# A gated-linear-attention trunk: the last two segments projected together and scanned as eight tiles, with feed-forward norms inside the scan

### What is the reference?

```
def _gla_mixer(x, w_in, w_gate_up, b_gate, gn, w_out):      # 4 heads, chunks of 64
    q, k, v, r, gl = split(x @ w_in)                        # 512 | 512 | 1024 | 1024 | 16
    log_a = log_sigmoid(gl @ w_gate_up + b_gate) / 16
    cum = cumsum(log_a within the chunk);  tot = cum[last]
    k_dec = k * exp(tot - cum)
    S = exp(tot) * S + k_dec^T v                            # state after the chunk
    o = q S                                                 # every frame reads it
    o = rmsnorm_per_head(o) * gn * silu(r)
    return o @ w_out

def _conv_ffn(x, w_up, conv_w, w_down):
    g, u = split(x @ w_up)                                  # 2816 each
    return (silu(causal_dwconv(g, conv_w)) * u) @ w_down

x = x + _gla_mixer(rmsnorm(x)); x = x + _conv_ffn(rmsnorm(x))
x = x + _short_conv_mixer(rmsnorm(x)); x = x + _conv_ffn(rmsnorm(x)); return rmsnorm(x)
```

### What was edited?

Segments 2 and 3 are projected by one function, `gla_second`, and scanned by one call of eight steps. Tiles 14 and 15, whose place holds the output gate of segment 1, are loaded and normed within that projection. A norm is split: `norm_a` is its ScalarE half, `norm_b` its VectorE half and the transpose; in the scan the first is placed at the end of a step, the second before the second value projection of the next. Twelve feed-forward norms (tiles 0 to 11) are now in the scan and four among the left-over steps. The output weights are folded before the first scan (`late_wo`), not in its second step. The query weights are the first thing on their queue, some small VectorE work at the start stands later, and the first feed-forward weights go into the place of segment 2's output gate.

```diff
-A_S2, A_HB = 98560, 102656
+A_S2, A_HB = 98560, 112896
+A_SR, A_QT = A_S2, A_S2 + 8192
...
-        self.gla_scan(0, 8)
-        for sg in (2, 3):
-            self.gla_project(sg)
-            self.gla_scan(4 * sg, 4)
+        self.gla_scan(0)
+        self.gla_second()
+        self.gla_scan(8)
...
+        return self.norm_b((self.rstd_tile(i), gname, i), by_pe)
+
+    def norm_a(self, gname, i):
+
+        self.normed.append((self.rstd_tile(i), gname, i))
+
+    def norm_b(self, what, by_pe=False):
+        nc = self.nc
+        s, gname, i = what
...
+    def norms_b(self):
+        while self.normed:
+            self.norm_b(self.normed.pop(0))
...
+                    ring = self.ring0 if p < nb and o == 0 else self.ring
+                    g = ring.load(wup[:, :, (j0 + o) * 128:(j0 + o + p) * 128], 128, [KC, p * 128])
+                    u = ring.load(wup[:, :, DFF + (j0 + o) * 128:DFF + (j0 + o + p) * 128], 128, [KC, p * 128])
...
-        self.dve.op([], [self.bones], lambda: nc.vector.memset(self.onesV[:], 1.0 / DV))
         self.sp.dma(self.X[:, 0, :], xv[0], [], self.bX[0])
         self.load_gamma("a_norm")
+        self.sp.dma(self.X[:, 1, :], xv[1], [], self.bX[1])
         self.sp.dma(self.consts[:], self.consts_d, [], [self.bconst])
-        for i in range(1, 4):
+        for i in range(2, 4):
             self.sp.dma(self.X[:, i, :], xv[i], [], self.bX[i])
-        self.dve.op([self.bconst], [self.bones], lambda: nc.vector.tensor_copy(self.identb[:], self.ident))
...
+        self.pool.dma(self.Wq[:], win[:, :, 0:512], [], self.bWq)
         self.dve.op([], [self.bWGU], lambda: nc.vector.memset(self.WGU[:], 0.0))
         self.pool.dma(self.WGU[0:17, :], self.a_wgu, [], [self.bWGU])
         self.pool.dma(self.Wg[:], win[:, :, 3072:3088], [], [self.bWg])
-        self.pool.dma(self.Wq[:], win[:, :, 0:512], [], self.bWq)
-        self.pool.wait(self.bX[3][0].w)
         self.dve.op([], [self.bGL], lambda: nc.vector.memset(self.GL[:], 0.0))
         self.dve.op([], [self.bGL], lambda: nc.vector.memset(self.GL[0:17, :], 1.0))
+        self.dve.op([], [self.bones], lambda: nc.vector.memset(self.onesV[:], 1.0 / DV))
+        self.dve.op([self.bconst], [self.bones], lambda: nc.vector.tensor_copy(self.identb[:], self.ident))
+        self.pool.wait(self.bX[3][0].w)
...
+            self.load_gamma("f_norm0")
...
+        self.late_wo()
...
-    def gla_project(self, sg):
-
-        g = 4 * sg - 1
-        self.g_gate(sg)
-        self.g_stats(g - 1)
-        self.g_update(g, 0)
-        self.g_softplus(4 * sg)
-        self.g_q(sg, 0)
-        self.g_gated(g - 1)
-        self.g_update(g, 1)
-        self.g_q(sg, 1)
-        self.g_softplus(4 * sg + 1)
-        self.g_out(g - 1)
-        self.g_read(g)
-        self.g_q(sg, 2)
-        self.g_decay(4 * sg)
-        self.g_stats(g)
-        self.g_q(sg, 3)
-        self.g_gated(g)
+    def gla_second(self):
+
+        nc = self.nc
+        self.g_gate(2)
+        self.g_stats(6)
+        self.g_update(7, 0)
+        self.g_softplus(8)
+        self.g_q(2, 0)
+        self.g_gated(6)
+        self.g_update(7, 1)
+        self.g_q(2, 1)
+        self.g_softplus(9)
+        self.g_out(6)
+        self.g_read(7)
+        self.g_q(2, 2)
+        self.g_decay(8)
+        self.g_stats(7)
+        self.g_q(2, 3)
+        self.g_gated(7)
+        self.x_last()
         for j in range(KC):
-            self.g_r(sg, j)
+            self.g_r(2, j)
             if j == 2:
-                self.g_out(g)
-            if j == 4:
-                self.g_decay(4 * sg + 1)
-        if sg == 2:
-            self.x_last()
-
-    def gla_scan(self, g0, n):
-
-
-        norms = {2: [10], 3: [11], 4: [8], 5: [9], 8: [12], 9: [13], 10: [14], 11: [15]}
+                self.g_out(7)
+                self.norm_a("a_norm", 14)
+                self.norm_a("a_norm", 15)
+                self.norms_b()
+                self.g_decay(9)
+        for j in range(HEADS):
+            self.g_q(3, j)
+
+        self.SRs[3], self.bSRs[3] = self.at("gl_sr3", A_WQ, [128, KC, SEG], BF16, KC)
+        for j in range(KC):
+            self.g_r(3, j)
+        XNA, bXNA = self.at("xna", A_XNA, [128, KC, 1024], BF16, 8)
+        self.XN[0] = XNA
+        self.bXN = bXNA + self.bXN[8:]
+
+    def gla_scan(self, g0):
+
+
+        n = 8
+        norms = {g: [("a_norm", 7 + g)] for g in range(1, 7)}
+        for g, ts in ((8, (0,)), (9, (1, 2)), (10, (3,)), (11, (4, 5)), (12, (6,)), (13, (7, 8)), (14, (9, 10)),
+                      (15, (11,))):
+            norms[g] = [("f_norm0", t) for t in ts]
         for g in range(g0, g0 + n):
             i = g - g0
-            if g == 12:
-                XNA, bXNA = self.at("xna", A_XNA, [128, KC, 1024], BF16, 8)
-                self.XN[0] = XNA
-                self.bXN = bXNA + self.bXN[8:]
-            if g == 3:
-                self.g_gate(1)
+            if g % 8 == 3:
+                self.g_gate((g + 1) // 4)
             ahead = 1 <= i < n - 1
             if ahead:
                 self.g_softplus(g + 1)
@@ -915,23 +942,17 @@
                 self.g_gated(g - 2)
             if i >= 1:
                 self.g_update(g - 1, 1)
-            if g >= 12:
-                self.norm_tile("f_norm0", 2 * i)
+            self.norms_b()
             self.g_v(g, 1)
-            for t in norms.get(g, []):
-                self.norm_tile("a_norm", t)
             if ahead:
                 self.g_decay(g + 1)
-            if g == 1:
-                self.late_wo()
             if i >= 2:
                 self.g_out(g - 2)
             if i >= 1:
                 self.g_read(g - 1)
-            if g >= 12:
-                self.norm_tile("f_norm0", 2 * i + 1)
-            if g == 8:
-                self.load_gamma("f_norm0")
+            for what in norms.get(g, []):
+                self.norm_a(*what)
+        self.norms_b()
 
     def gla_end(self):
 
@@ -939,27 +960,33 @@
         t, bufs = self.at("wring", A_RING, [128, NSLOT * 1024], BF16, 1)
         rb = [Buf("ring%d" % i) for i in range(NSLOT)]
         for i in range(4):
-            rb[i].inherit(self.bWq[0])
             rb[4 + i].inherit(self.bWk[0])
         self.ring = Ring(self.pool, NSLOT, t, rb)
+        self.ring.head = 4
+
+        t, bufs = self.at("wfirst", A_SR, [128, 4 * 1024], BF16, 4)
+        self.ring0 = Ring(self.pool, 4, t, bufs)
         self.pairs = (0, 1, 2, 3)
         self.singles = (4, 5)
 
         def n(i):
-            self.norm_tile("f_norm0", i)
+            self.norm_a("f_norm0", i)
         return [lambda: (self.g_stats(g - 1), self.g_update(g, 0)),
-                lambda: (self.g_gated(g - 1), self.g_update(g, 1), n(8)),
-                lambda: (self.g_out(g - 1), self.g_read(g), n(9)),
-                lambda: (self.g_stats(g), n(10)),
-                lambda: (self.g_gated(g), n(11)),
-                lambda: (self.g_out(g), n(12)),
-                lambda: (n(13), n(14)),
-                lambda: n(15)]
+                lambda: (self.g_gated(g - 1), self.g_update(g, 1), n(12)),
+                lambda: (self.norms_b(), self.g_out(g - 1), self.g_read(g), n(13)),
+                lambda: (self.g_stats(g), self.norms_b()),
+                lambda: (self.g_gated(g), n(14)),
+                lambda: (self.g_out(g), self.norms_b()),
+                lambda: n(15),
+                lambda: self.norms_b()]
...
```

More of the change, by code:

```diff
@@ L233, in __init__ @@
         self.nnorm = 0
+        self.normed = []
         self.DEC = nc.alloc_sbuf_tensor("dec", [128, HEADS, T // CH], F32)
@@ L338, in norm_tile @@
     def norm_tile(self, gname, i, by_pe=False):
+        return self.norm_b((self.rstd_tile(i), gname, i), by_pe)
+    def norm_a(self, gname, i):
+        self.normed.append((self.rstd_tile(i), gname, i))
+    def norm_b(self, what, by_pe=False):
         nc = self.nc
+        s, gname, i = what
         g = GNORM[gname] % 2
-        s = self.rstd_tile(i)
         self.dve.op(self.bX[i] + [self.bRST[s], self.bGB[g]], [self.bXTM[s]], lambda: nc.vector.scalar_tensor_tensor(
@@ L415, in scratch @@
             G[s], (bG[s],) = self.at("ffn_g", A_S1 + s * 4128, [128, 2 + 1024], F32)
-            A[s], (bA[s],) = self.at("ffn_a", A_S1 + 8256 if s else A_S2, [128, 1024], F32)
+            A[s], (bA[s],) = self.at("ffn_a", A_S1 + 8256 if s else A_QT, [128, 1024], F32)
         def pump():
@@ L431, in ffn @@
                 j0 = g0 + jj
-                self.ring.align()
+                if not (first and left):
+                    self.ring.align()
                 if l == 0 and j0 == 4:
@@ L440, in ffn @@
                 for p in pieces:
-                    g = self.ring.load(wup[:, :, (j0 + o) * 128:(j0 + o + p) * 128], 128, [KC, p * 128])
-                    u = self.ring.load(wup[:, :, DFF + (j0 + o) * 128:DFF + (j0 + o + p) * 128], 128, [KC, p * 128])
+                    ring = self.ring0 if p < nb and o == 0 else self.ring
```

(9 more changed lines are left out.)

### What does the profiler show before the change?

The page is one execution under the profiler, slowest core; times in us unless marked ns, Lnnn a source line. Parts: engine busy times, 40 slices in busy tenths (PEclk is TensorE's granted clock), DMA queues, the critical chain, the costliest instruction groups (busy, mean ns, idle before and its releaser), DMA issues.

```text
span 1549.2 us, 19807 instructions; the slowest of 8 cores (1541.5 to 1549.2 us)
## 1 busy us (share of the span) xinstructions
PE 1456.9 (94%) x6960; PEld 660.5 (43%) x6960; DVE 808.1 (52%) x992; ACT 662.1 (43%) x1081; POOL 68.4 (4%) x102
## 2 busy tenths in 40 slices
PE   4889998976779999999999999999999999999998
PEld 2444443432334444444444444444444444444443
DVE  2246625254645535554557655567555445545567
ACT  3556655564745204411445433334544024403455
POOL 1000000000010000000000000100010000000000
PEclk9999999998889999999999999999999999999999
DMA  9931002222160311232026633344531222022204
GB/s 199 174 107 24 8 28 42 28 45 51 37 113 15 55 20 22 48 55 41 2 46 102 103 41 42 55 63 80 90 55 17 39 42 48 12 43 42 48 35 183
DMA packets 120336, 89.09 MB, mean 58 GB/s; under 512 B 62495, under 2 KB 107824, under 8 KB 120240
## 3 DMA queue, kind: packets, MB, share of 16 engines
q0 software_dynamic: 54336, 49.34, 21.4%
q1 hardware_dynamic: 65904, 38.50, 10.2%
HBM read 114.09 MB, written 8.39 MB: 79 GB/s over the span
## 4 chain that ended last, share of the span: by engine, by line
PE 87%; ACT 4%; DMA 3%; DVE 3%; issue 2%; POOL 0%; ACTq 0%; DVEq 0%; SPq 0%
PE PS L465 38%; PE PS L394 26%; PE PS L536 10%; PE PS L714 10%; ACT xtm L330 1%; DMA xnb_u<-xtm 1%; DMA wq_u<-a_w_in 1%; DVE gl_s_u L812 1%; PE PS L762 1%; PE PS L769 1%; PE PS L804 1%; DMA consts_sb<-consts 0%; DVE xtm L343 0%; DVE PS L856 0%; DMA X<-a_w_out 0%
## 5 line engine op out<-in xcount | busy, mean ns | idle before, releaser
L465 PE MATMUL PS<-xnb_u,wring_u 128*128 128x512 bf16 x1408 | 307.3, 380 | 12.7 <-DMA xnb_u<-xtm 12.7
L465 PE MATMUL PS<-xna_u,wring_u 128*128 128x512 bf16 x1408 | 309.0, 381 | 7.8 <-DMA xna_u<-xtm 7.8
L394 PE MATMUL PS<-wring_u,ffn_h_u 128*128 128x512 bf16 x1408 | 304.9, 379 | 0.0
L401 DVE TENSOR_TENSOR X<-X,PS 128x512 f32<-128x512 f32 x256 | 173.1, 685 | 156.3 <-PE PS L394 155.9
L478 ACT ACTIVATE ffn_a_u<-PS,vecs_sb 128x1024 f32<-128x1024 f32 x88 | 98.0, 1114 | 292.2 <-PE PS L465 292.2
L465 PEld LDWEIGHTS PS<-xnb_u,wring_u 128*128 128x128 bf16 x1408 | 138.0, 98 | 180.2 <-issue 15.1
L465 PEld LDWEIGHTS PS<-xna_u,wring_u 128*128 128x128 bf16 x1408 | 138.1, 98 | 175.3 <-issue 11.4
L394 PEld LDWEIGHTS PS<-wring_u,ffn_h_u 128*128 128x128 bf16 x1408 | 137.8, 98 | 166.1
L491 ACT ACTIVATE ffn_a_u<-ffn_a_u 128x1024 f32<-128x1024 f32 x88 | 93.0, 1057 | 224.8 <-DVE ffn_a_u L487 224.7
L492 DVE TENSOR_TENSOR ffn_h_u<-ffn_a_u,PS 128x1024 bf16<-128x1024 f32 x88 | 107.5, 1221 | 119.4 <-ACT ffn_a_u L491 112.8
L485 DVE SCALAR_TENSOR_TENSOR ffn_a_u<-ffn_g_u,vecs_sb,ffn_a_u 128x1024 f32<-128x1024 f32 x88 | 113.0, 1285 | 87.2 <-ACT ffn_g_u L484 82.6
(11 more groups left out here) (93 smaller groups left out, 1040.2 us busy)
## 6 DMA issues: line engine op xcount, KB each, us to landing
wring_u<-f_w_up POOLq DMA_DIRECT2D x14, 1024.0 KB, 10.9
wring_u<-f_w_down POOLq DMA_DIRECT2D x44, 256.0 KB, 6.3
X<-x SPq DMA_DIRECT2D x16, 512.0 KB, 10.1
out<-X SPq DMA_DIRECT2D x16, 512.0 KB, 2.6
wring_u<-f_w_up POOLq DMA_DIRECT2D x8, 768.0 KB, 9.4
wring_u<-b_w_in POOLq DMA_DIRECT2D x12, 512.0 KB, 7.7
X<-a_w_out SPq DMA_DIRECT2D x8, 512.0 KB, 11.1
gamma<-gam SPq DMA_DIRECT2D x5, 512.0 KB, 6.9
```

The costliest lines, as they stand in the source:

```text
L394: ins = nc.tensor.matmul(self.PS[:, b, :], Y[:, k, yi * 128:(yi + 1) * 128], w[k].ap[:, n * 512:(n + 1) * 512], start=(k == 0), stop=(k == ...
L401: lambda: nc.vector.tensor_tensor(xs, xs, self.PS[:, b, :], ALU.add))
L465: ins = nc.tensor.matmul(self.PS[:, bank0 + t, :], blk.ap[:, kc, q * 128:(q + 1) * 128], self.xn(kc, hh * 8 + t * 4), start=(kc == 0), sto ...
```

### What were the times without the change?

| what | value |
|---|---|
| time, median of 3 runs | 1561.19 us (1560.36 to 1562.42) |
| the profiled execution's own time | 1550.63 us |
| its span in the trace, slowest core | 1549.2 us (cores: 1541.5 to 1549.2) |
| TensorE matmuls busy | 1456.9 us, 94% |
| VectorE, ScalarE busy | 808.1 us (52%), 662.1 us (43%) |
| chain that ended last | TensorE 87%, ScalarE 4%, DMA 3%, VectorE 3% |
| TensorE busy from 0 to 20, 360 to 380, 380 to 420 us | 3.71, 13.03, 29.27 us |
| granted clock from 360 to 380, 420 to 700, 700 to 1100 us | 0.78, 0.98, 1.00 |

### What did the forecast say?

The prediction took TensorE to bound the kernel, with the gain in its waits and the low clock behind them. Its terms, -17, -4, -5, -4, -6 and -2, summed to -38 us: 1523 us, range 1506 to 1543 us.

### Faster or slower?

Faster: a run takes 1.7% less time than it did.

The changed kernel took 1534.55 us, the kernel before 1560.78 us in the same comparison: ratio 0.9826, 95% interval 0.9807 to 0.9846. A second comparison gave 1534.46 against 1551.81 us: 0.9888 (0.9872 to 0.9903). Times are medians of all runs of a kernel, ratios are of the means of its fast runs alone, as single runs fell into a slower state of the chip (1727.98 us, one of four of the changed kernel in the first comparison). So the changed kernel repeats within 0.1 us and the kernel before does not: it took 1560.78, 1551.08 and 1551.81 us in three comparisons. Its profiled execution, 1550.63 us, belongs to the shorter two; no trace here shows what the 10 us more of the first were.

What follows compares the result with a forecast made beforehand.

Steps and rivals of the forecast that it cites:

- The waits before and among the first feed-forward units: Between second scan and first full feed-forward block: 14 of 31 us of TensorE waits remain, -17 us, and -4 for clock.
- The joined projection and the lighter steps: Segments 2 and 3: one scan restart removed and the gate moved, -5 us net; shorter waits in tiles 12 to 15, -4.
- The way to the other side: Eight-tile scan waits 3.55 us every step, 28 us; tile loads and crowded first transfers cost 15: 1566 us; slower 0.05.
- Folding the output weights early: Folding before the first scan takes away a 3.42 us wait and the slow stretch behind it: -6 us.
- The query weights first: At the start: saves the first projection's 1.91 us and some of the start, less delay of first input tiles: -2 us.
- the second term: Joined projection of segments 2 and 3, -5 us net, and shorter waits in the scan's tiles 12 to 15, -4 us.

### Why the prediction had the direction and overstated the gain

The main cause of the measured gain is the joining of the two segments. With the joined projection and the eight-tile scan alone, and everything else as before, the kernel took 1531.33 us against 1551.08 (19.8 us less); the whole change took 1534.46 us against 1551.81 (17.4 us less), and 1534.55 against 1560.78 in the first comparison. About half of it is the restart and the gate that no longer waits, half that the norms 0 to 7 are spread over eight steps: with them crowded two by two into the last four steps the joined kernel took 1543.04 us against 1551.81.

The prediction forecast -38 us, 1523 us with 1506 to 1543; measured were 1534.55 us. The direction was right and the range holds, but the gain was 26.2 us in the first comparison and 17.4 in the second. The chances were too sure: if same means within 2%, both ratios (0.9826 and 0.9888) are the same, for which I had given 0.02. Its terms, against the stages of the traces (-13.4, -9.6, -4.4, +3.7, and +3.3 and +2.2 that it had no term for, are the 18.2 us of the mean span):

- *The waits before and among the first feed-forward units, -17 and -4 for the clock.* This is the mis-sized step, and it was taken for the main gain. The wait for tile 7's norm went (7.84 to 0.47 us), but the stretch behind it fell only from 70.4 to 64.4 us: -13.4 in all. I had said that the out-projection, norm and transpose of tile 15 stay one chain, and then left too little of it: of 31 us of waits I kept 14, and there remain 0.47, 2.67, 4.38 and 10.49, 18.0 in the four places, with a new one of 2.87 behind an addition on VectorE, so 20.9. The waits gave 10.4 us where I took 17, and 7.4 of these lie before the feed-forward; the other 3 are faster matmuls, where I took 4. Nor did I charge the scan for the four norms that it takes over. With eight norms put back among the left-over steps the stretch there grew by 4.8 us, the one to the first feed-forward matmul shrank by 3.0, and the time was 1534.83 us: moving them is worth nothing that can be measured.
- *The joined projection and the lighter steps, -5 and -4.* The stretch from the gate of segment 2 to the feed-forward fell by 17.0 us, 9.6 without the 7.4 of tile 7's wait counted above. The sum is right by luck: two errors cancel. On the slowest cores the waits of the two restarts and the gate (3.22, 3.55 and 5.37 us) became one of 0.42 (3.1 to 3.5 with whole norms), so 11.7 us went where I took 5: I had counted one restart, and feared that ScalarE would stand behind the load of tiles 14 and 15, but in the joined projection TensorE's timeline has no wait. The short waits in the steps did not shrink by 4, they grew from 6.0 to 10.9 us; the rest is faster matmuls (the gate's 8 took 3.57 us, now 1.89). Both the four more norms and the split of the norms make them: on one core the short waits are 1.1 us with eight whole norms, one per step, 6.4 with eight split ones, 6.5 with twelve whole and 10.5 with twelve split. The way to the other side that I had named, 3.55 us in every step or 28 us, came in part, with these 10.9 us. With one whole norm per step and no more than eight in the scan the stretch falls by 19.9.
- *Folding the output weights early, -6.* The first steps of the scan take 4.4 us less, and the wait of 3.42 us is 0.35; no run moved the folding alone.
- *The query weights first, -2.* The wrong sign: the first key projection starts 3.7 us later than before, and 1.7 us later than in the changed kernel with the old start, which took 1531.34 us. (It starts at 85.2 to 87.2 us in the four traces with the old start and at 88.9 to 89.9 in the four with the new one, so the sign is clear and the size is not.) I had charged only a delay of the first input tiles; what came late were the constants and the gate weights.
- *Not foreseen:* the first scan is 3.3 us longer. Whole norms in the old place bring it back from 67.5 to 64.2 us. And 2.2 us are given back behind the first matmul on tiles 8 to 15, hardly more than the 1.9 us by which the same instructions differ there between two traces.

The waits of the second term, before the change (the restart at segment 2, and a step of the last scan):

```profile
233.82 0.39 PE L804 MATMUL PS<-gl_v_u,gl_kd_u 64*128 64x256 bf16 x4 [3.22 <-DVE gl_s_u L812]
...
348.56 0.61 PE L804 MATMUL PS<-gl_v_u,gl_kd_u 64*128 64x256 bf16 x4 [2.22 <-DVE gl_s_u L812]
```

and two of the short waits in the steps of the joined scan, after it:

```profile
268.02 1.89 PE L406 MATMUL PS<-wo_u,gl_of_u 128*128 128x512 bf16 x8 [1.42 <-DVE gl_of_u L874]
...
342.71 3.61 PE L406 MATMUL PS<-wo_u,gl_of_u 128*128 128x512 bf16 x16 [2.17 <-DVE gl_of_u L874]
```

The start. ScalarE and VectorE at the start, before the change:

```profile
9.36 0.23 DVE L581 CAST identb<-consts_sb 128x128 bf16<-128x128 f32 x1 [7.64 <-DMA consts_sb<-consts]
...
9.69 0.29 ACT L332 ACTIVATE rst<-ss,cst 128x1 f32<-128x1 f32 x1 [0.96 <-DVE identb L581]
```

and after it:

```profile
13.41 0.23 DVE L635 CAST identb<-consts_sb 128x128 bf16<-128x128 f32 x1 [10.06 <-DMA consts_sb<-consts]
13.73 0.30 ACT L333 ACTIVATE rst<-ss,cst 128x1 f32<-128x1 f32 x1 [5.85 <-DVE identb L635]
```

The logarithm of the first norm needs no identity matrix, but the program tracks the identity, the epsilon and the ones as one buffer, so a norm cannot go on before the cast. With the constants issued behind tile 1, beside 1024 KB of query weights that now start first, that cast came 4 us later, and the norm with it (5.85 us idle instead of 0.96). The gate weights, 32 KB, came behind the query weights: on these two cores they landed 25.8 us after they were asked for instead of 11.1, and TensorE waits the 5.75 us before the gate at 29.04. The Trainium skill, "DMA: Bandwidth & Descriptors", section "Queues, rings and completion order", says that each DMA engine takes packets in turn from the queues that it has work for; the later landing of the constants fits that, though no run here moved the query weights alone.

The first scan: ScalarE in one step, before.

```profile
161.63 1.02 ACT L834 ACTIVATE gl_of_u<-PS 128x1024 bf16<-128x1024 f32 x1 [0.43 <-PE PS L829]
162.55 0.59 ACT L752 ACTIVATE gl_sp_u<-PS 128x512 f32<-128x512 f32 x1
```

ScalarE in the same step after the change; the line L331 is the half of a norm that was moved to the end of the step.

```profile
162.18 1.03 ACT L851 ACTIVATE gl_of_u<-PS 128x1024 bf16<-128x1024 f32 x1 [2.03 <-PE PS L846]
163.10 1.05 ACT L331 ACTIVATE xtm<-X 128x1024 bf16<-128x1024 f32 x1
...
164.83 0.58 ACT L769 ACTIVATE gl_sp_u<-PS 128x512 f32<-128x512 f32 x1
```

The next tile's gate work starts 2.65 us after the square of line L851 instead of 0.92, ScalarE's evictions in that step follow later, and TensorE stands where none of its lines showed a wait before, once in a step:

```profile
159.73 1.89 PE L406 MATMUL PS<-wo_u,gl_of_u 128*128 128x512 bf16 x8 [0.64 <-ACT gl_v_u L294]
...
173.16 1.89 PE L406 MATMUL PS<-wo_u,gl_of_u 128*128 128x512 bf16 x8 [0.64 <-ACT gl_v_u L294]
```

The distance of these two lines is a step: 13.43 us. Before, the key projections of the same two tiles start at 149.15 and 161.79 us, 12.64 apart.

The chain of tile 15 among the left-over steps, ScalarE of the changed kernel (the first line is an eviction of the last feed-forward unit, the second squares the residual of tile 15, the third is the end of its scale, the last two are the loading of a function table and the activation of the unit):

```profile
397.53 1.12 ACT L492 ACTIVATE ffn_a_u<-PS,vecs_sb 128x1024 f32<-128x1024 f32 x1 [9.17 <-PE PS L479]
...
399.93 1.05 ACT L331 ACTIVATE xtm<-X 128x1024 bf16<-128x1024 f32 x1
...
402.84 0.20 ACT L335 ACTIVATE rst<-rst 128x1 f32<-128x1 f32 x1
403.06 1.28 ACT L505 ACT_TABLE_LOAD   x1
404.35 1.06 ACT L505 ACTIVATE ffn_a_u<-ffn_a_u 128x1024 f32<-128x1024 f32 x1
```

and VectorE, which first completes the residual of tile 15:

```profile
394.08 0.69 DVE L413 TENSOR_TENSOR X<-X,PS 128x512 f32<-128x512 f32 x1 [1.67 <-PE PS L406]
...
405.58 1.22 DVE L506 TENSOR_TENSOR ffn_h_u<-ffn_a_u,PS 128x1024 bf16<-128x1024 f32 x1 [2.71 <-ACT ffn_a_u L505]
406.72 1.28 DVE L351 SCALAR_TENSOR_TENSOR xtm<-X,rst,gamma 128x1024 bf16<-128x1024 f32 x1
```

The scale of the norm is ready at 403.04 us; VectorE's half starts at 406.72, because in program order it stands behind the product of the last unit, which waits for its activation (1.28 us of that is the loading of the table). That is 3.7 of the 10.49 us which TensorE waits. As much again lies ahead of it: the residual was complete at 394.77 us and its square starts at 399.93, because ScalarE first waits 9.17 us for the matmuls of the last unit, whose evictions stand before it. Of the 16.6 us from the residual to TensorE's next matmul the norm stands 8.9 behind other work of its engines; this reading is of the trace, no run placed either half earlier.

Behind: after the wait of 10.49 us 64 matmuls take 16.57 us, 0.259 us each. The mean granted clock of the first 20 us from there is 0.87, then 1.00; before the change 0.92, then 1.00. From there to the short convolution the cores take 430.8 us on average, 429.7 before: some of the waiting that was saved may have been paid again in clock. The short convolution takes 223.9 us instead of 222.7; there TensorE waits for a transpose and runs slowly behind the wait on some cores. The waits alone are 1.8 us on average instead of 1.5, and 1.5 in the second trace of the changed kernel, so they are not shown to be longer. On the slowest core:

```profile
862.10 7.86 PE L550 MATMUL PS<-xnb_u,wring_u 128*128 128x512 bf16 x24 [4.22 <-DMA xnb_u<-xtm]
```

Before, on its slowest core, the wait was 1.32 us and the 24 matmuls took 5.34.

What stays open is the kernel before in the first comparison, 1560.78 us where two later ones, on two different chips, gave 1551.08 and 1551.81; on which chip the first was taken is not on record. By the traces the change is worth some 18 us, not 26.

### What carries over to other kernels?

Restarting a software pipeline costs twice: its fill, and the crowding of whatever side work must fit into the shorter run; joining two short runs gave 20 us here, half by each. Work moved out of a tail is only worth what the tail's last chain does not need: count the chain of the last tile by itself, and charge the place that takes the work over. When an order of requests is changed, look for buffers that are tracked as one, since a norm can wait for a matrix that it does not read.

### What did the runs show of the hardware that was not expected?

The same program took 1560.78 us in one comparison and 1551.08 and 1551.81 in two others, while the changed one took 1534.55 and 1534.46: the ratio of the two moved from 0.9826 to 0.9888 with it, so one comparison alone does not settle half a per cent.

A wait on TensorE that got shorter was followed by more slow matmuls, not fewer: the 20 us behind the 10.49 us wait had a granted clock of 0.87, those behind the 12.70 us wait of the kernel before 0.92. The 21.3 us ahead had 0.74 in both. The length of the wait alone does not tell how long the low clock lasts: the 64 matmuls behind it took 16.57 us after 10.49 us, 15.41 after 12.71 with joining alone, and 16.69 after 13.04 with eight norms left over.
